# Spacing the weight casts of a hybrid decoder layer: every fourth rope tile, the last five in the channel mixer

### What does this kernel compute?

```python
def _prompt_layer(x, norm1_g, w_in, sinks, w_pa, w_pb, w_o, norm2_g, w_gu, w_down):
    qa, ka, va, qb, kb, vb, gate_a, gate_b = _project(x, pos, norm1_g, w_in)      # rmsnorm, x @ w_in, rope
    oa, _ = _banded_attention(qa, ka, va, sinks.reshape(N_KV_A, GROUP_A))
    for gi, (win, dil) in enumerate(DILATED_PAIRS):                               # (128,1), (512,4), (2048,16)
        q = _to_residues(qb[:, :, gi], dil)[:, :, :, None, :]
        o, lse = _banded_attention(q, _to_residues(kb[:, :, gi], dil), _to_residues(vb[:, :, gi], dil), None)
        ...
        states_b.append(jnp.stack([kb[:, S - rows:, gi], vb[:, S - rows:, gi]], axis=2))
    ob = _merge_dilated(outs, lses, x.dtype)
    y = _finish(x, oa, ob, gate_a, gate_b, w_pa, w_pb, w_o, norm2_g, w_gu, w_down)

def _finish(x, oa, ob, gate_a, gate_b, w_pa, w_pb, w_o, norm2_g, w_gu, w_down):
    m = gate_a * (oa.reshape(B, S, Q_A_WIDTH) @ w_pa) + gate_b * (ob.reshape(B, S, OUT_B_WIDTH) @ w_pb)
    x = x + m @ w_o
    gu = _rmsnorm(x, norm2_g) @ w_gu
    return x + (jax.nn.silu(gu[..., :D_FF]) * gu[..., D_FF:]) @ w_down
```

### Which lines change?

One pack is cast at every fourth rope tile from tile 4 on, which makes 20 packs. The last five are cast in the mixer's first group, one behind each of the first five blocks of 128 output channels. What is cast, and what is loaded when, stays as it was.

```diff
+    def cast(self):
+        if self.casts < 25:
+            self.add("cast", i=self.casts)
+            self.casts += 1
+
...
         n = self.slot(s, "a", i)
-        if s == 0 and self.casts < 25 and self.r >= 4 and self.r % 3 == 0:
-            self.add("cast", i=self.casts)
-            self.casts += 1
+        if s == 0 and self.r >= 4 and self.r % 4 == 0:
+            self.cast()
         r = self.r
...
                 self.add("pa", 1.73, G=G, s=s, g=g, oc=oc, n=n, bank=self.ring8())
                 self.add("pb", 0.43, G=G, s=s, g=g, oc=oc, bank=self.ring8())
+                if G == 0:
+                    self.cast()
```

### Where does the old version spend its time?

One profiled execution on the slowest core, in us unless ns is written; L12 is line 12 of the kernel. 1 busy time (PEld: TensorE's weight loads), 2 busy tenths in 40 slices (PEclk: granted clock), 3 DMA queues, 4 the chain that ended last, 5 costly groups with the idle time before them and its releaser, 6 DMA issues.

```text
span 2710.9 us, 39038 instructions; the slowest of 8 cores (2685.1 to 2710.9 us)
## 1 busy us (share of the span) xinstructions
PE 2341.5 (86%) x12816; PEld 1206.2 (44%) x12816; DVE 1045.9 (39%) x1519; ACT 1072.8 (40%) x1945; POOL 433.5 (16%) x333
## 2 busy tenths in 40 slices
PE   2796888799999999899998888999999998973445
PEld 1464545444444444443665454444444444432322
DVE  3455665432232332423456654222313314125441
ACT  3453479934133252341554699321312203112111
POOL 1354332010100100102543321100101001000000
PEclk9898999999999999999999999999999999985558
DMA  7498653156585765659576743455656656453326
GB/s 191 79 115 116 123 91 69 43 201 223 184 260 180 244 215 196 229 190 222 138 161 175 144 94 102 156 187 194 220 181 228 205 165 240 159 185 129 121 69 229
DMA packets 83280, 450.69 MB, mean 166 GB/s; under 512 B 10178, under 2 KB 29458, under 8 KB 52658
## 3 DMA queue, kind: packets, MB, share of 16 engines
q1 hardware_dynamic: 74306, 390.36, 45.2%
q0 software_dynamic: 8784, 57.86, 12.9%
HBM read 460.61 MB, written 144.74 MB: 223 GB/s over the span
## 4 chain that ended last, share of the span: by engine, by line
PE 75%; DVE 8%; DMA 6%; issue 5%; ACT 4%; POOL 1%; DVEq 0%; POOLq 0%; SPq 0%; ACTq 0%
PE pbank L941 23%; PE pbank L955 11%; PE pbank L748 9%; PE pbank L889 8%; PE pbank L901 4%; PE pbank L925 4%; DMA pb<-arena 3%; PE pbank L775 3%; PE pbank L815 2%; DMA arena<-wb_b 2%; DVE arena L1539 1%; ACT arena L1195 1%; DVE arena L1425 1%; PE pbank L975 1%; DMA arena<-xp 1%
## 5 line engine op out<-in xcount | busy, mean ns | idle before, releaser
L941 PE MATMUL pbank<-arena 128*128 128x512 bf16 x2816 | 617.0, 381 | 8.4 <-DVE arena L1354 8.4
L941 PEld LDWEIGHTS pbank<-arena 128*128 128x128 bf16 x2816 | 275.6, 98 | 340.5 <-issue 16.9
L748 PE MATMUL pbank<-arena 128*128 128x512 bf16 x1344 | 330.7, 392 | 36.6 <-DVE arena L1354 28.4
L955 PE MATMUL pbank<-arena 128*128 128x512 bf16 x1408 | 305.2, 379 | 0.0
L1451 DVE TENSOR_TENSOR arena<-pbank,arena 128x512 bf16<-128x512 f32 x176 | 121.7, 692 | 468.7 <-PE pbank L941 451.7
L1093 ACT ACTIVATE arena<-arena 128x1024 bf16<-128x1024 f32 (+1 forms) x99 | 104.0, 1050 | 431.8 <-DVE arena L1460 287.8
L1211 ACT ACTIVATE arena<-pbank 128x512 f32<-128x512 f32 x176 | 105.1, 597 | 410.1 <-PE pbank L941 409.9
L1740 POOL TENSOR_TENSOR arena<-arena 128x512 bf16<-128x512 f32 x64 | 80.7, 1264 | 1117.8 <-DVE arena L1435 1117.8
L1170 ACT ACTIVATE arena<-pbank 128x512 bf16<-128x512 f32 (+1 forms) x400 | 235.6, 592 | 49.6 <-PE pbank L825 44.1
L889 PE MATMUL pbank<-arena 128*128 128x512 bf16 x1024 | 231.5, 379 | 0.0
L748 PEld LDWEIGHTS pbank<-arena 128*128 128x128 bf16 x1344 | 133.6, 101 | 186.1 <-issue 64.3
(11 more groups left out here) (150 smaller groups left out, 3021.3 us busy)
## 6 DMA issues: line engine op xcount, KB each, us to landing
arena<-wb_b SPq DMA_DIRECT2D x207, 1024.0 KB, 6.5
arena<-xp SPq DMA_DIRECT2D x64, 512.0 KB, 9.5
sb<-cb SPq DMA_DIRECT2D x32, 1022.0 KB, 9.5
wb_b<-wb POOLq DMA_DIRECT2D x23, 1024.0 KB, 16.2
yp<-arena POOLq DMA_DIRECT2D x32, 512.0 KB, 3.9
arena<-wb_b SPq DMA_DIRECT2D x18, 768.0 KB, 5.5
arena<-cb SPq DMA_DIRECT2D x48, 256.0 KB, 2.9
arena<-wa POOLq DMA_DIRECT2D x10, 1024.0 KB, 14.6
```

The source lines that it names most:

```text
L748: mm = pe.matmul(PB(it["bank"]), w[:, c8, it["c0"]:it["c0"] + 128], hT[:, c8, t * 512:(t + 1) * 512], start=(c8 == 0), stop=(c8 == 7))
L941: mm = pe.matmul(PB(bank), w[:, c8, c0 + (fc % 2) * 128:c0 + (fc % 2 + 1) * 128], h2T[:, c8, :], start=(c8 == 0), stop=(c8 == 7))
L955: mm = pe.matmul(PB(it["bank"]), aT[:, 8 * part + f, j * 128:(j + 1) * 128], w[:, f, :], start=(part == 0 and f == 0), stop=(part == 2 and ...
```

### How fast was the old version?

| | us |
|---|---|
| median of 3 runs | 2711.15 |
| the profiled execution's own time | 2713.06 |
| its span on the profiled core (6) | 2710.9 |
| TensorE busy, 12816 matmuls | 2341.5 |
| ScalarE busy | 1072.8 |
| VectorE busy | 1045.9 |
| GpSimd busy | 433.5 |

### What was predicted before the run?

The prediction took VectorE's waits for key state stores, beside TensorE and transfers, to bound the attention stage, and TensorE the mixer's first group. It summed -19 + 9 = -10 us to 2701 us, within 2678 to 2724 us.

### Did it help?

Run time went up by 0.55%.

The change made the kernel slower: a median of 2729.21 us against 2711.15 us, and a ratio to the kernel before of 1.0055 with a 95% interval of 1.0035 to 1.0076. (Two of the five runs after and one of the five before, in which one die was granted a much lower clock, are left out of the ratio and count in the medians; the others took 2721 to 2729 us after and 2707 to 2711 us before.) On the profiled cores, which are core 6 before and core 7 after, the spans are 2710.9 us and 2718.9 us.

What follows compares the result with a forecast made beforehand.

Steps and rivals of the forecast that it cites:

- What bounds the attention stage: First sequence's attention stage: VectorE stood idle for the key state's stores for 32.2 us in five waits, the longest 17.1 us.
- The size of that gain: Attention stage: half of the 32.2 us of store waits goes, and 3 us more as TensorE's clock falls less: -19 us.
- The casts' own cost: Mixer's first 30 us: five casts added, 5 x 7.4 = 37 us of engine time.
- The cost in the mixer: Mixer's first group: weight loads behind a cast take 15 to 20 us; two or three late by 3 to 5 us: +9 us.
- The forecast lead: Mixer's first group: a weight load is asked for about 12 us before it is needed.
- The strongest way to the other side: Store waits only move to other tiles, while mixer weight loads come 5 to 8 us late four times: 2735 us.
- its second half: Mixer part of the 2735 us case: weight loads come late by 5 to 8 us four times.

### Why was the prediction wrong?

Predicted were 2701 us, 10 us faster, within 2678 to 2724 us; measured were 2729.21 us as a median and 1.0055 as a ratio, about 15 us slower.

**The main cause.** Five casts of weight packs, moved from the attention stage into the first group of the channel mixer, hold up the loads of the weights that this group needs at once. The group took 66.8 us before and 95.6 us after, as means of eight cores. With the wider spacing kept and no cast in the mixer the group took 66.8 us again and the kernel 0.9938 of its time before; with the five casts in the mixer alone, and the spacing as before, it took 94.6 us and the kernel 1.0107.

**What bounds the attention stage: right.** The prediction said that VectorE stood idle for the key state's stores while casts filled the DMA engines. With casts at every fourth rope tile and not every third this wait fell from 24.3 to 9.3 us per core, and the mixer started 15.1 us earlier.

**The size of that gain: near.** The term was -19 us, half of the 32.2 us of the slowest core and 3 us for the clock. It measured -15.1 us with the change; in the four other kernels with the wider spacing the mixer started 17.1 to 18.5 us earlier. It read the size from the core that waited longest, while the mean of eight was three quarters of it (24.3 us), and let half of it go, while 15.0 of the 24.3 us went; that these two cancel in part is luck.

**The casts' own cost: right in number, by luck.** 5 x 7.4 = 37 us of all sixteen engines was forecast; the transfer records of core 7 have 38.9 us. The forecast took the cost for fixed, and all five packs for 1 MB where two have 0.75 MB. The same five casts took 25 to 27 us on the eight cores when they ran in the attention stage's tail, with 2.6 us for a packet of 32 KB on core 7; in the mixer, beside its loads, such a packet took 4.5 us.

**The cost in the mixer: this is the step that failed.** The prediction took the first group to have room for the casts, let a weight load land in 15 to 20 us behind one, counted two or three loads 3 to 5 us late, and added +9 us. The term measured +28.8 us. One load took 46.0 us to land and kept TensorE waiting for 29.5 us; on other cores two loads shared it. The waits are 25.4 us of the mean, and the other 3.4 us are TensorE's own work, which grew behind them: eight matmuls took 3.57 us at half speed behind the longest wait and 1.89 us before it. The forecast lead, about 12 us from asking to need, was not the mistake: for this load it was 16.8 us.

Two things made the term three times too small, and the first could have been read in the trace of the kernel before:

First, the group had no room. The prediction set the 37 us beside DMA shares of 0.30 and 0.42 in "the first 30 us of the mixer", but the first of these was taken from 520 to 560 us, and the mixer began at 540.4 us on that core. From there to 570 us the share is 0.59 (core 6 of the kernel before: length, busy time and instructions of each engine, clock, DMA share, GB/s):

```profile
540.40:570.00 29.60, 29.60 (x140) 13.41 (x139) 7.79 (x12) 8.78 (x14) 5.30 (x5) 1.00 0.59 213
```

That is 17 us of the DMA engines' time already taken; 37 us more make 54 us of transfers asked for in 30. Over the whole group the share was 0.54 of 66.8 us, or 36 us; with 38.9 us of casts that is 75 us in 67. While the late load was on its way, from 529.2 to 575.3 us, the DMA engines of the changed kernel's core 7 were busy all the time, and the casts' queue had most of it, the loads' queue little (packets, MB, share):

```profile
q0 software_dynamic: 288, 3.93, 71.4%
q1 hardware_dynamic: 727, 3.48, 27.9%
```

Casts 11 us apart and not 5.6 moved the wait to other loads and left 21.4 of the 28.8 us.

Second, most of a cast's packets are large: a pack of 1 MB goes in packets of 32 KB that hold an engine for 4.5 us here, while a load's are 8 KB and take 0.3 us. The same five casts with the large packets cut to 4 KB occupied the engines as long (38.9 us) and cost 15.5 us, not 28.8. A load issued at 529.2 us landed at 575.2 us, after casts that were issued later, at 533.6, 539.6 and 544.8 us, had landed at 553.8, 564.1 and 574.4 us. The Trainium skill, on the page "DMA: Bandwidth & Descriptors", section "Queues, rings and completion order", states that each DMA engine takes turns between its queues, one whole packet at a time. By that rule each of the load's 8 packets on an engine can stand behind one packet of the casts. The trace agrees in that neither queue waited for the other to run empty: from 545 to 552 us 122 packets of the casts' queue and 121 of the loads' started, and from 552 to 575 us 89 and 206. Strict turns, one recorded packet each, are not shown by these numbers.

**The strongest way to the other side: not the one that happened.** It had the store waits move to other tiles and four loads come 5 to 8 us late, for 2735 us. The store waits did shrink. The sum of its second half, 20 to 32 us, was the right size, and the prediction gave that size only to the unlikely case.

**What stays open.** Of the 28.8 us, 13.3 go with the packet size and 5.8 with the group's four input tiles (2 MB) ahead on the same queue, each changed alone; whether these two add up was not tried. That the remainder is the lack of room is argued from the 54 us in 30 and the 75 us in 67, and not shown by a run of its own. At what the casts cost in the attention stage's tail, about 26 us, the second sum would be 62 us in 67 and the first 43 in 30; why their packets take longer beside the loads is open. Nor was it tried whether smaller packets alone would shorten the store waits in the attention stage.

### What carries over to other kernels?

Before background transfers are moved out of a stage, add their engine time to what the new stage moves itself, over the stretch in which its own loads fall due: here 39 + 36 us into 67 us cost 29 us, and put into the attention stage's tail (DMA share 0.34 from 400 to 510 us with the casts in it, no key stores) the same transfers cost nothing that the runs show. Take the share over the very stretch in which they will run. A background transfer in large packets can do more harm to an urgent one than its bytes tell: here the same bytes in small packets took 13.3 us less. A stretch in which the compute engine is busy all the time is a bad place to try: here every microsecond of waiting for a load went into the time.

### What did the runs show of the hardware?

- The urgent load was served worse than the bulk beside it: of three each, the changed kernel's weight loads issued from 519 to 575 us took 38.5 us in the median, its 1 MB casts 24.5 us, though the casts read and write more bytes.
- How a float32 to bf16 copy between device memories is cut depends on whether its rows touch: whole packs went in packets of 32 KB (4.5 us), half packs of 2048 columns in packets of 4 KB (0.39 us), packs of 3072 columns in packets of 6 KB (0.62 us). The engine time of the five casts was 38.9 us either way on core 7.
- The engine time of a cast depends on what runs beside it. The same five took 25 to 27 us on the eight cores in the attention stage's tail, and 37 to 39 us in the mixer's first group.
- A long wait for a weight load was followed by matmuls at half speed: 3.57 us for eight that take 1.89 us behind the wait of 29.5 us. On core 7 the granted clock from 520 to 560 and from 560 to 600 us was 0.86 and 0.76 in the changed kernel, and 1.00 in both before.
